# Scores blocks in shared PSUM banks, spare pieces in two banks, output projections tile by tile

**Profiler page.** How to read it: one execution, slowest core, us unless ns; L and a number is a source line. 1 busy time by engine, 2 the same in 40 slices (tenths; PEclk the granted TensorE clock), 3 DMA queues, 4 the chain that set the end, 5 groups by cost and what they waited for, 6 DMA issues and landing times.

```text
span 2277.7 us, 27715 instructions
## 1 busy us (share of the span) xinstructions
PE 2231.0 (98%) x10226; PEld 1819.8 (80%) x10226; DVE 849.1 (37%) x1312; ACT 815.4 (36%) x1097; POOL 1009.0 (44%) x850
## 2 busy tenths in 40 slices
PE   8999999999999999999999999999999999999998
PEld 6777878888888888888777788888886777888887
DVE  6434666632441111221455443231224445333212
ACT  4235665423332232221344333332223534333321
POOL 5431244644554445555322254445554314444553
PEclk9999999999999999999999999999999999999999
DMA  5222122323222322333211222222333202232222
GB/s 184 75 75 69 43 87 80 111 98 106 93 93 92 103 100 76 100 104 111 80 61 43 74 92 92 101 84 96 106 111 101 66 29 74 96 107 92 82 99 78
DMA packets 34312, 202.95 MB, mean 89 GB/s; under 512 B 3964, under 2 KB 6268, under 8 KB 15804
## 3 DMA queue, kind: packets, MB, share of 16 engines
q1 hardware_dynamic: 31532, 192.94, 24.7%
q0 software_dynamic: 2704, 8.97, 1.3%
HBM read 199.74 MB, written 2.15 MB: 89 GB/s over the span
## 4 chain that ended last, share of the span: by engine, by line
PE 88%; issue 6%; DVE 2%; POOL 2%; ACT 1%; DMA 1%; DVEq 0%; SPq 0%; POOLq 0%; ACTq 0%; PEldq 0%
PE bank L327 27%; PE bank L329 26%; PE bank L328 26%; PE bank L553 1%; PE bank L532 1%; POOL w_low L992 1%; PE bank L806 1%; PE bank L794 1%; PE bank L820 1%; DVE pool_a L2007 1%; PE bank L541 1%; DMA bias<-distance_table 0%; PE bank L752 0%; PE bank L706 0%; PE bank L866 0%
## 5 line engine op out<-in xcount | busy, mean ns | idle before, releaser
L992 POOL TENSOR_TENSOR w_low<-raw,w_high 128x512 fp32r<-128x512 f32 (+2 forms) x768 | 955.9, 1276 | 1136.8 <-ACT w_high L1112 1136.8
L327 PE MATMUL bank<-x_low,w_high 128*128 128x512 f32 x1728 | 689.4, 399 | 17.8 <-DVE x_low L1813 9.3
L328 PE MATMUL bank<-x_high,w_high 128*128 128x512 f32 x1728 | 675.9, 391 | 0.0
L329 PE MATMUL bank<-x_high,w_low 128*128 128x512 f32 x1728 | 675.7, 391 | 0.0
L1112 ACT ACTIVATE w_high<-raw 128x2048 fp32r<-128x2048 f32 (+1 forms) x192 | 344.4, 1794 | 564.1 <-PE bank L329 564.1
L327 PEld LDWEIGHTS bank<-x_low,w_high 128*128 128x128 f32 x1728 | 326.5, 189 | 91.7 <-POOL w_low L1059 9.3
L328 PEld LDWEIGHTS bank<-x_high,w_high 128*128 128x128 f32 x1728 | 326.7, 189 | 71.7 <-issue 4.1
L329 PEld LDWEIGHTS bank<-x_high,w_low 128*128 128x128 f32 x1728 | 326.3, 189 | 69.0
L327 PE MATMUL bank<-act_low,w_high 128*128 128x512 f32 (+1 forms) x550 | 209.5, 381 | 0.0
L328 PE MATMUL bank<-act_high,w_high 128*128 128x512 f32 (+1 forms) x550 | 209.3, 381 | 0.0
L329 PE MATMUL bank<-act_high,w_low 128*128 128x512 f32 (+1 forms) x550 | 209.3, 381 | 0.0
(11 more groups left out here) (260 smaller groups left out, 2696.5 us busy)
## 6 DMA issues: line engine op xcount, KB each, us to landing
raw<-wmain SPq DMA_DIRECT2D x144, 1024.0 KB, 4.9
raw<-wdown SPq DMA_DIRECT2D x48, 704.0 KB, 4.1
bias<-distance_table POOLq DMA_DIRECT2D x28, 256.0 KB, 3.5
raw<-wmain SPq DMA_DIRECT2D x4, 512.0 KB, 8.5
x_residual<-x SPq DMA_DIRECT2D x4, 512.0 KB, 7.3
out<-qk SPq DMA_DIRECT2D x8, 256.0 KB, 2.2
matrices<-mats SPq DMA_DIRECT2D x1, 512.0 KB, 11.5
r_blocks<-rg POOLq DMA_DIRECT2D x1, 512.0 KB, 6.7
```

Source lines behind the costliest of these rows:

```text
L327: pe.matmul(target, sh, ml, start=start and k == 0, stop=False)
L328: pe.matmul(target, sh, mh, start=False, stop=False)
L329: last = pe.matmul(target, sl, mh, start=False, stop=stop and k == n - 1)
L992: pool.tensor_tensor(wl[:, c, part], raw[:, c, part], wh[:, c, part].bitcast(F32), ALU.subtract).then_inc(low_ready, 1)
```

**Starting point.**

| what | value |
|---|---|
| time of the profiled execution | 2279.66 us |
| span | 2277.7 us |
| TensorE (PE) busy | 2231.0 us, 98% |
| VectorE / ScalarE / GpSimd busy | 849.1 / 815.4 / 1009.0 us |
| granted clock, mean | 0.992 |
| DMA, mean | 89 GB/s |
| even attention with its projection | about 1094 to 1291 us of the span |
| odd attention with its projection | about 1752 to 1902 us of the span |

**Task.**

```python
# first layer of the second block ("even")
s_moba, s_diff = q @ k.T * scale + bias              # causal, 8 heads of 64, and 4 heads with two maps of 64
o_moba = softmax(s_moba) @ v
o_diff = rmsnorm((softmax(s1) - lam * softmax(s2)) @ v, subln_g) * (1 - lam_init)
h = h + concat(o_moba, o_diff) @ even_w_out          # 1024 x 1024
h = h + conv_ffn(rmsnorm(h, ffn_norm[0]))
# second layer ("odd")
o_dil = dilated_attention(qc, kc, vc, bias)          # 8 heads of 64
o_mla = softmax((q_nope @ k_nope.T + rope(q_rope) @ rope(k_rope).T) * scale) @ v    # 4 heads of 128
h = h + concat(o_dil, o_mla) @ odd_w_out             # 1024 x 1024
h = h + conv_ffn(rmsnorm(h, ffn_norm[1]))
```

**Change tried.** Scores blocks 0 and 2 share bank 0, in disjoint columns; blocks 1 and 3 have banks 1 and 3. Spare pieces alternate between banks 7 and 2, with one counter of reads for each. In `project_out` the first-half products of tiles 6 and 7 stay open in banks 4 and 5 and the second half is added to them there; all second halves run tile by tile instead of tiles 0 to 3 together, k outermost. The refills inside attention are made in two halves of 1024 columns, the first behind block 1 and the second behind block 3; the signal to GpSimd comes with the second. The normalisation of the four diff heads is spread over four blocks, and three small sums of squares come behind the first product of the odd value projection.

```diff
-for _use in ([("mq", t) for t in range(8)] + [("eturn", t) for t in range(4)] + [("eout", t) for t in range(8)]
+for _use in ([("mq", t) for t in range(8)] + [("eturn", t) for t in range(4)] + [("eout", t) for t in range(6)]
              + [("rot", 0), ("uq", 4), ("uq", 5), ("rot", 1), ("rot", 2)] + [("uq", j) for j in range(4)]
              + [("uk", j) for j in range(4)] + [("uv", b) for b in range(4)]
-             + [("oturn", t) for t in range(4)] + [("oout", t) for t in range(8)]):
+             + [("oturn", t) for t in range(4)] + [("oout", t) for t in range(6)]):
     SPARE[_use] = len(SPARE)
-TURN_BANK = (4, 5, 7, 6)
-OUT_BANK = (2, 3, 0, 1, 4, 5, 6, 7)
+SPARE_BANK = {use: (7, 2)[n % 2] for use, n in SPARE.items()}
+SCORES = ((0, 0), (1, 0), (0, P), (3, 0))
+TURN_BANK = (3, 0, 1, 6)
+OUT_BANK = (7, 2, 3, 0, 1, 6, 4, 5)
...
+        def spare_free(eng, *uses):
+            for use in uses:
+                eng.wait_ge(spare_read(use), SPARE[use] // 2 + 1)
...
-                if g:
-                    pe.wait_ge(sem("s_read"), 4 * (g - 1) + b + 1)
+                read = (4 * g - 1, 4 * g - 2, 4 * g + 1, 4 * g)[b]
+                if read > 0:
+                    pe.wait_ge(sem("s_read"), read)
+                target = bank[SCORES[b][0]][:, SCORES[b][1]:SCORES[b][1] + n]
...
-                if SPARE[use]:
-                    pe.wait_ge(sem("spare_read"), SPARE[use])
-                return bank[7][:, :]
+                if SPARE[use] > 1:
+                    pe.wait_ge(spare_read(use), SPARE[use] // 2)
+                return spare_bank(use)
...
-                return products(target, [(wh[:, n % 2, w], wl[:, n % 2, w])], [(h[k], l[k])], start=k == 0, stop=k == 3)
+                whole = t >= 6
+                return products(target, [(wh[:, n % 2, w], wl[:, n % 2, w])], [(h[k], l[k])],
+                                start=k == 0 and not (whole and half), stop=k == 3 and not (whole and not half))
...
-                free = (("pt_even", 2 * units), ("pt_odd", 2 * units), ("spare_read", SPARE[name, 5] + 1), ("y_read", units))
+                pe.wait_ge(sem("s_read"), 4 * units)
                 for h in range(4):
                     if h == 3:
                         for t in (6, 7):
-                            pe.wait_ge(sem("s_read"), 4 * units)
+                            pe.wait_ge(sem("pt_odd" if t % 2 else "pt_even"), 2 * units)
                             for k in range(4):
-                                last = out_product(name, 0, t, k, bank[t - 6][:, :])
-                            last.then_inc(sem("spare_ready"), 1)
+                                out_product(name, 0, t, k, bank[OUT_BANK[t]][:, :])
                     pe.wait_ge(sem("y_read"), units - heads * (3 - h))
-                    pe.wait_ge(sem(free[h][0]), free[h][1])
                     turn(bank[TURN_BANK[h]], first + h).then_inc(sem("turned"), 1)
                 credit(read, 4)
-                for k in range(4):
-                    pe.wait_ge(sem("turn_read"), turned + k + 1)
-                    for t in range(4):
-                        if k == 0 and t >= 2:
-                            pe.wait_ge(sem("spare_read"), SPARE[name, 4 + t] + 1)
-                        last = out_product(name, 1, t, k, bank[OUT_BANK[t]][:, :])
-                        if k == 3:
-                            last.then_inc(sem(ready), 1)
-                for t in range(4, KT):
+                spare_free(pe, (name, 4), (name, 5))
+                for t in range(KT):
                     for k in range(4):
+                        if t == 0:
+                            pe.wait_ge(sem("turn_read"), turned + k + 1)
                         last = out_product(name, 1, t, k, bank[OUT_BANK[t]][:, :])
                     last.then_inc(sem(ready), 1)
...
+            def compressed_sums():
+                for t in range(3):
+                    pe.wait_ge(sem("c_square"), t + 1)
+                    pe.matmul(bank[6 + t // 2][:, :], ones, tmpb[:, t % 2, :], start=t != 1,
+                              stop=t != 0).then_inc(sem("c_sum"), 1)
+            token_major("ov", 2, acts(xh, xl), "ov_ready", "ov_read", [("oqk_read", 16), ("token_copied", 3)],
+                        compressed_sums)
...
-            def spare_refill(use, c, n):
-
-                act.wait_ge(sem("spare_ready"), SPARE[use] + 1)
-                refill(c, n)
+            def spare_refill(use, c, n, second):
+                part = slice(CHUNK // 2, CHUNK) if second else slice(0, CHUNK // 2)
+                if not second:
+                    act.wait_ge(sem("spare_ready"), SPARE[use] + 1)
+                    act.wait_ge(raw_landed[c], 16 * (n // 2 + 1))
+                half = act.activation(wh[:, c, part], raw[:, c, part], ACT.Copy)
+                if second:
+                    half.then_inc(high_ready, 1)
...
-                        if b == 1:
-                            refilled(g)
+                        spare_out(g, b)
+                        if b % 2:
+                            refilled(g, b == 3)
...
-                spare_refill((name, 7), 1, BASE[name] + 3)
+                refill(1, BASE[name] + 3)
                 for t in range(KT):
-                    if t == 4:
+                    if t == 3:
                         act.wait_ge(sem(ready), 4)
                         refill(0, BASE[name] + 4)
...
-                        if g == MOBA and b == 3:
-                            diff_normed()
-                        spare_read(g, b)
+                        if MOBA + 1 <= 4 * (g - MOBA) + b + MOBA <= MOBA + 4:
+                            diff_normed(4 * (g - MOBA) + b - 1)
...
-                        half_added(name, 6)
-                        half_added(name, 7)
-                    turn_low(name, 1, h, bank[TURN_BANK[h]][:, :], high + h + 1, "turn_read")
-                dve.wait_ge(sem("spare_read"), SPARE[name, 7] + 1)
+                    turn_low(name, 1, h, bank[TURN_BANK[h]][:, :], high + h + 1, sem("turn_read"))
+                spare_free(dve, (name, 4), (name, 5))
```

More of the change, by code:

```diff
@@ L261, in tile, with spare_bank, spare_read @@
             return t[:, bass.ds(k, 1), :].rearrange("p a s -> p (a s)")
+        def spare_bank(use):
+            return bank[SPARE_BANK[use]][:, :]
+        def spare_read(use):
+            return sem(f"spare_read_{SPARE[use] % 2}")
+        def spare_free(eng, *uses):
+            for use in uses:
+                eng.wait_ge(spare_read(use), SPARE[use] // 2 + 1)
         def cut(k, n):
@@ L401, in feature_major, with token_major @@
                             tiles(i, 2 + c, c, j)
-            def token_major(name, chunks, x, ready, read, free_after):
+            def token_major(name, chunks, x, ready, read, free_after, behind_first=None):
                 for s, v in free_after:
@@ L420, in token_major @@
                                 last.then_inc(sem(ready), 1)
+                            if behind_first and c == 0 and b == 0:
+                                behind_first()
             def paired(name, chunks, x0, x1, ready, read0, read1, free_after, x0_ready=None, x1_ready=None,
@@ L521, in scores @@
                         pe.wait_ge(sem("rope_staged"), g - MLA + 1)
-                if g:
-                    pe.wait_ge(sem("s_read"), 4 * (g - 1) + b + 1)
+                read = (4 * g - 1, 4 * g - 2, 4 * g + 1, 4 * g)[b]
+                if read > 0:
+                    pe.wait_ge(sem("s_read"), read)
+                target = bank[SCORES[b][0]][:, SCORES[b][1]:SCORES[b][1] + n]
                 if kind == "mla":
                     if g == MLA and b == 0:
-                        pe.wait_ge(sem("spare_read"), SPARE["uv", 3] + 1)
+                        spare_free(pe, ("uv", 2), ("uv", 3))
                         pe.wait_ge(sem("roped"), 3)
-                    pe.matmul(bank[b][:, 0:n], qs[:, u, q], mla_qk[:, 4 + 2 * m + u, 0:n], start=True, stop=False)
-                    last = pe.matmul(bank[b][:, 0:n], gs[:, u, q], qk[:, 11, 0:n], start=False, stop=True)
+                    pe.matmul(target, qs[:, u, q], mla_qk[:, 4 + 2 * m + u, 0:n], start=True, stop=False)
+                    last = pe.matmul(target, gs[:, u, q], qk[:, 11, 0:n], start=False, stop=True)
                 else:
                     k = {"moba": 4, "diff": 12, "dil": 4}[kind] + m
-                    last = pe.matmul(bank[b][:, 0:n], qs[:, u, q], qk[:, k, 0:n], start=True, stop=True)
+                    last = pe.matmul(target, qs[:, u, q], qk[:, k, 0:n], start=True, stop=True)
                 last.then_inc(sem("s_ready"), 1)
@@ L585, in moba_product @@
             def moba_product(t, k):
-                target = spare(("mq", t)) if k == 0 else bank[7][:, :]
+                target = spare(("mq", t)) if k == 0 else spare_bank(("mq", t))
                 if t % 2 == 0 and k % 2 == 0:
@@ L601, in out_product @@
                 h, l = YS[name, half]
```

(72 more changed lines are left out.)

**Estimate beforehand.** TensorE, busy 98% of the span, was taken to bound the kernel; only idle and low-clock time could be won. Terms -13 + 4 + 2.5 - 3 = -9.5 us gave 2270 us, range 2263 to 2277.

**Outcome.** The edit hardly moved the run time (-0.4%).

| | before | after |
|---|---|---|
| median | 2279.9 us (8 runs, 2276.57 to 2282.62) | 2270.55 us (8 runs, 2267.63 to 2272.58) |
| ratio to before, 95% interval | | 0.996 (0.9951 to 0.9969) |
| span of the profiled execution | 2277.7 us | 2269.5 us |
| TensorE busy | 2231.0 us | 2223.1 us |

The change makes the kernel 9.35 us faster, 0.4%. The number of TensorE products is the same, so the gain can only be idle time and time at the low clock. The span less TensorE's busy time is 46.7 us before and 46.4 us after: the idle time taken away at the seams came back behind refills inside attention, and the gain stands in busy time, since an instruction lasts longer while the clock is low.

A forecast was written before the change was run, and what follows sets the result against it.

The forecast's parts named there:

- The seams between projection and feed-forward block: Between output projections and feed-forward blocks: both TensorE idles and their slow stretches go, 2 x 6.6 = 13 us gained.
- The reading that TensorE waits for the sixth residual read: At the first seam, TensorE's 3.8 us idle is a wait for the sixth residual read, though the profile names w_low.
- VectorE doesn't keep pace with 2.7 us a tile: At the seams, the forecast claimed the opposite: tile by tile, VectorE keeps pace with TensorE's 2.7 us a tile.
- Refills in halves: Inside attention: low parts start later and biases queue behind; 4 us lost at unit 9, 2.5 us at 1822.47 and unit 22.
- The small waits: Second spare bank, spread normalisation and moved sums remove waits of 1 to 1.7 us each, some 3 us in all.
- The strongest way to the other side: Three late biases each bring a slow stretch, 14 us lost; one seam returns 6.6 us, small waits 3 us: 2284 us.

**Why the prediction came out as it did.**

The forecast was 2270 us in a range of 2263 to 2277, and the kernel takes 2270.55 us instead of 2279.9 us. The main cause of the gain is the order of the output projections' second halves: made tile by tile, they start VectorE's residual chain earlier, and TensorE no longer stands idle, and then runs slowly, before the feed-forward blocks. With that order alone put back the changed kernel takes 2284.06 us, 13.5 us more, which is over the whole gain of 9.35 us. But that the sum hit the time to within 1 us is luck: two of its terms were much too small, and they have opposite signs. (Differences between kernels that were run at different times are uncertain by about 2 us, since the kernel before itself took 2279.9 us in one set of runs and 2277.96 us in the other.)

- **The seams between projection and feed-forward block: 13 us forecast, 12.4 us in the traces, 13.5 us with the order put back.** Mechanism and size held: before, TensorE was idle for 3.7 us at each, and a stretch at half the clock followed. The reading that TensorE waits for the sixth residual read, and not for w_low as the profile says, held too: in the kernel before and in the one with the order put back the product starts 0.55 to 0.57 us after that read ends, and in the changed kernel, where w_low was done 2.3 us before, it starts 0.56 us after it. One clause was too bright: VectorE doesn't keep pace with 2.7 us a tile. At the first seam it took 17.8 us for five tiles (1273.69 to 1291.47), 3.6 us each, because GpSimd makes low parts in part of that stretch. The idle is gone only because tiles 6 and 7 are still being multiplied. There is hardly any slack left: at the first seam TensorE is still idle for 0.1 us.
- **Refills in halves: 6.5 us lost by the forecast (4 at unit 9, 2.5 at units 22 and 24); 12.8 us measured.** This term was mis-sized by half. With the refills whole again and all else changed the kernel takes 2257.72 us, and halves put alone into the kernel before cost 14.9 us (2292.9 against 2277.96 us). The mechanism was the one named: the signal to GpSimd comes with the second half, and the low part, the query and the bias (the table that VectorE adds to a unit's scores) queue behind it. Two sizes were wrong. At unit 9 the second half was done at 1207.9, not at 1205: on ScalarE it queues behind the unit's last exponent, which itself waited 2.0 us for VectorE. So the bias was used at 1219.19, 4.4 us later than before and not 1 to 2 us, and this place lost 6.6 us and not 4. And unit 23, whose bias kept nobody waiting before, lost 5.9 us instead of part of 2.5: a wait of 3.3 us on TensorE, and a granted clock of 0.50 with it.
- **The small waits: 3 us forecast, 11.1 us in the traces.** I took only the waits that the list shows over 1 us. The second spare bank alone is worth 7.6 us: with each spare piece made to wait until the one before it was read, the changed kernel takes 2278.17 us, as long as before. In units 16 to 21 these are eight waits of 0.3 to 0.5 us on TensorE, 2.8 us in all, that the changed kernel doesn't have; in unit 24 the second bank lets the transposes of finished heads go on while a bias is late. With the three sums of squares put back before the odd value projection, the traces differ by 2.7 us, more than the wait of 1.7 us, and the clock dips with that wait. Part of the 2.5 us gained by unit 9 can be chance, as the place of the slow stretches there moved another kernel by 1.8 us.
- **The strongest way to the other side, 2284 us,** assumed that three late biases cost 14 us while one seam alone comes back and small waits give 3 us. The biases did cost that, 14.8 us in the traces. It failed in the other half: both seams came back, and the small steps were worth nearly four times as much.

On TensorE's clock: nearly every idle of 3 us or more in these stages has a stretch at half the clock (1.2 GHz) at it or behind it, in which a product of 512 columns starts every 427 ns instead of every 227 ns. It isn't certain: in the kernel with the sums put back, TensorE was idle for 3.1 us up to 1188.46, and the granted clock was 1.00 from there to 1204. And an idle of 1.7 us can have one too, as at the sums. The Trainium skill, page "TensorE: Matmul & The Clock Gate", section "Wait — 56ns, not 53.3ns?", gives 426.7 ns for the cold array, and the trace agrees. For the warm array it gives 215.7 ns, where this trace has 227 ns for fp32r; the measurement decides here.

What stays open: the parts don't add up (the seams -13.5, the second bank -7.6 and the sums -2.7, with the refills +12.8, give -11.0 against -9.35 measured; with each part taken against the kernel before in its own runs they give -16.8). One reason is probably that the second bank is worth more while biases are late: 4.6 us of its loss came behind unit 21. Whether the shared bank of scores blocks 0 and 2, without which there is no second spare bank, has a price of its own wasn't tried, nor was the spread normalisation by itself.

**What to carry to other kernels.**

On an engine that is 98% busy, a wait can be worth more than its own length, by the slow stretch that comes with it, and many waits of 0.3 us at piece after piece can be worth as much as the one of 3 us that the list shows first. Before a signal is moved later by splitting the work ahead of it, follow everything that queues behind it on the next engine to its latest user: here conversions of 1.0 us instead of 1.9 us on ScalarE cost about 13 us on TensorE. Where an order of work is chosen, let the first tile of a chain be done first. Check a wait's named releaser against the code and against a kernel in which the two candidates end at different times: two candidates that both ended a constant time before the product could not be told apart in the kernel before alone.

**What the runs showed that was not expected.**

VectorE and GpSimd slow each other where both work on SBUF. The changed kernel's timeline at the first seam, both engines:

```profile
1273.39 5.68 POOL L1012 TENSOR_TENSOR w_low<-raw,w_high 128x512 fp32r<-128x512 f32 x4 [10.29 <-ACT w_high L1132]
...
1275.17 1.31 DVE L1653 SCALAR_TENSOR_TENSOR x_low<-x_residual,columns,x_high 128x512 fp32r<-128x512 f32 x1 [0.79 <-ACT x_high L1145]
1276.41 1.51 DVE L1662 COPY temp_b<-temp_a 128x512 f32<-128x512 f32 x1
...
1279.31 0.75 DVE L1653 SCALAR_TENSOR_TENSOR x_low<-x_residual,columns,x_high 128x512 fp32r<-128x512 f32 x1 [0.79 <-ACT x_high L1145]
```

The same operation of VectorE takes 1.31 us while GpSimd works and 0.75 us when it doesn't, and GpSimd's four pieces take 5.68 us instead of 4.9 us. The copy of 1.51 us took 0.42 us at the same place in the kernel before, where GpSimd was idle. The residual read, which has one input in PSUM, takes 0.67 us with or without GpSimd at work. The Trainium skill, page "SBUF — State Buffer", section "SBUF: two separate sides", says that a VectorE instruction with two inputs in SBUF, or in a mode that uses two ports, and a GpSimd instruction that reads SBUF need the same pair of ports, under an exclusive lock which an instruction holds to its end, so that the other waits. Added times of 0.6 to 1.1 us, below one GpSimd piece (about 1.25 us), fit that; the lock itself no run here shows.
